# Recurrent input of a two-layer decoder trunk: three of four turns with tokens stationary, turned through memory

**Profile.** One profiled execution on the slowest core, in us unless ns is written; L12 is line 12 of the kernel. 1 busy time (PEld: TensorE's weight loads), 2 busy tenths in 40 slices (PEclk: granted clock), 3 DMA queues, 4 the chain that ended last, 5 costly groups with the idle time before them and its releaser, 6 DMA issues.

```text
span 2082.7 us, 27784 instructions
## 1 busy us (share of the span) xinstructions
PE 2075.3 (100%) x9566; PEld 1730.7 (83%) x9566; DVE 1268.0 (61%) x1247; ACT 969.6 (47%) x1164; POOL 21.3 (1%) x16
## 2 busy tenths in 40 slices
PE   9999999999999999999999999999999999999999
PEld 8898888888888888888888888888888888888887
DVE  6869666665554565555756565775655555555565
ACT  5596455443444443443644444454434434444442
POOL 0000010000000000000100000010000000000000
PEclk9999999999999999999999999999999999999999
DMA  7565758766766766776566667667667766766763
GB/s 258 194 202 189 234 181 258 247 203 201 241 220 185 241 224 202 212 240 191 179 210 203 211 218 234 200 206 250 222 212 212 241 205 208 236 218 224 241 213 121
DMA packets 243003, 447.13 MB, mean 215 GB/s; under 512 B 18400, under 2 KB 47328, under 8 KB 241888
## 3 DMA queue, kind: packets, MB, share of 16 engines
q1 hardware_dynamic: 237008, 436.73, 66.3%
q10 hardware_dynamic: 5904, 9.18, 1.4%
HBM read 419.63 MB, written 18.87 MB: 211 GB/s over the span
## 4 chain that ended last, share of the span: by engine, by line
PE 97%; DVE 1%; ACT 1%; issue 1%; DMA 0%; SPq 0%; DVEq 0%; ACTq 0%
PE ps L465 88%; PE ps L456 4%; PE ps L453 2%; PE ps L598 1%; DVE gate L1134 0%; PE ps L636 0%; PE ps L645 0%; DVE wl L1055 0%; DMA f<-in_x_dram 0%; ACT wh L759 0%; ACT gate L803 0%; PE ps L563 0%; PE ps L564 0%; PE ps L565 0%; DVE hid L1142 0%
## 5 line engine op out<-in xcount | busy, mean ns | idle before, releaser
L1055 DVE TENSOR_TENSOR wl<-wst,wh 128x1024 fp32r<-128x1024 f32 x742 | 886.4, 1219 | 373.6 <-ACT wh L759 370.9
L759 ACT ACTIVATE wh<-wst 128x1024 fp32r<-128x1024 f32 x742 | 770.2, 1059 | 686.5 <-PE ps L465 407.1
L465 PE MATMUL ps<-wh,xin 128*128 128x512 f32 x2816 | 756.1, 390 | 0.0
L465 PE MATMUL ps<-wh,hid 128*128 128x512 f32 x2560 | 695.8, 390 | 0.0
L465 PEld LDWEIGHTS ps<-wh,xin 128*128 128x128 f32 x2816 | 527.8, 188 | 108.8
L465 PEld LDWEIGHTS ps<-wh,hid 128*128 128x128 f32 x2560 | 479.5, 188 | 98.7
L465 PE MATMUL ps<-wl,xin 128*128 128x512 f32 x1408 | 433.5, 389 | 0.0
L465 PE MATMUL ps<-wl,hid 128*128 128x512 f32 x1280 | 404.6, 389 | 0.0
L465 PEld LDWEIGHTS ps<-wl,xin 128*128 128x128 f32 x1408 | 264.3, 188 | 54.9
L465 PEld LDWEIGHTS ps<-wl,hid 128*128 128x128 f32 x1280 | 240.3, 188 | 50.0
L456 PE MATMUL ps<-xin,wh 128*128 128x512 f32 x512 | 177.0, 396 | 0.0
(11 more groups left out here) (123 smaller groups left out, 562.9 us busy)
## 6 DMA issues: line engine op xcount, KB each, us to landing
wst<-in_mlp_w_dram SPq DMA_DIRECT2D x512, 512.0 KB, 4.8
wst<-in_moba_w_qkv_dram SPq DMA_DIRECT2D x96, 512.0 KB, 4.8
wst<-in_rg_w_in_dram SPq DMA_DIRECT2D x62, 512.0 KB, 4.4
wst<-in_rg_w_out_dram SPq DMA_DIRECT2D x32, 512.0 KB, 4.9
sq_by_quad<-f SPq DMA_DIRECT2D x128, 128.0 KB, 2.6
f<-sq_by_quad SPq DMA_DIRECT2D x32, 512.0 KB, 4.9
wst<-in_moba_w_out_dram SPq DMA_DIRECT2D x32, 512.0 KB, 4.9
f<-in_x_dram SPq DMA_DIRECT2D x8, 256.0 KB, 6.9
```

Of the source, the lines that this page charges most:

```text
L465: return pe.matmul(dst, src[:, c, part, a * P:(a + 1) * P], (wl if low else wh)[:, s, w], start=(c == 0 and part + low == 0), stop=(c == N ...
L759: act.activation(wh[:, off % SPLITS, :], wst[:, slot, :], ACT.Copy).then_inc(wh_done, 1)
L1055: dve.tensor_tensor(wl[:, off % SPLITS, :], wst[:, off % STAGE, :], wh[:, off % SPLITS, :], ALU.subtract).then_inc(wl_done, 1)
```

**Starting point.**

| what | value |
|---|---|
| median of 3 runs | 2084.79 us (2084.64 to 2085.05) |
| the profiled execution's own time | 2084.47 us |
| its span in the trace | 2082.7 us |
| TensorE busy | 2075.3 us (100%) |
| VectorE busy / ScalarE busy | 1268.0 us (61%) / 969.6 us (47%) |
| chain of waits: share of TensorE | 97% |
| high part of a block, ScalarE, L759 | 1059 ns each |
| low part of a block, VectorE, L1055 | 1219 ns each |
| TensorE's granted clock, whole span | 1.0 of full speed |

**Task.**

```python
D_MODEL = 2048; SEQ = 256; DEPTH = 2; CONV_WIDTH = 4
def _rglru_mixer(x, w_in, conv_w, conv_b, gate_a_w, ...):
    gate, u = jnp.split(x @ w_in, 2, axis=-1)
    u = lax.conv_general_dilated(u, conv_w[:, None, :], ...) + conv_b      # causal, 4 wide, per channel
    ub = u.reshape(bsz, seqlen, LRU_BLOCKS, LRU_BLOCK_W)
    r = jax.nn.sigmoid(jnp.einsum("bsnw,nwv->bsnv", ub, gate_a_w) + gate_a_b)
    i = jax.nn.sigmoid(jnp.einsum("bsnw,nwv->bsnv", ub, gate_x_w) + gate_x_b)
    ...                                                                      # a, b from r, i, lambda
    _, h = lax.associative_scan(_linear_recurrence_combine, (a, b), axis=1)
    return (jax.nn.gelu(gate) * h) @ w_out
# layer 0: this mixer, LayerNorm, MLP, LayerNorm; layer 1: attention, LayerNorm, MLP, LayerNorm
```

**Change tried.** Turns 0 to 2 of `u` hold tokens stationary: each uses two banks (0 and 1, 2 and 3, 0 and 1) and gives tokens in the partitions. ScalarE evicts each half in an order sorted by quarters of partitions, SyncE stores it to `sq_by_quad` and loads it back between two weight loads, and VectorE turns it in 32x32 blocks into `u3`. Turn 3 is as before, in banks 4 to 7. The orders of ScalarE and VectorE change with it: five blocks are split before the turning and the start of the convolution, and the last step of a turn's convolution comes after the turn's last split.

```diff
+U_TOKEN = NG - 1
+U_TURN = 5
...
+        u_out = f3[:, 0:1024].rearrange("p (q n) -> p q n", q=GROUP)
+        u_quad = f3[:, 1024:2048].rearrange("p (i n) -> p i n", i=GROUP)
...
-            with sp.Fori(1, NG) as t:
-                load_turn(w_in, D + t * COLS, B_U + t * BLOCKS)
+            def u_through(t):
+
+                def store():
+                    sp.wait_ge(u_evict, HALVES * (t + 1))
+                    for i in range(GROUP):
+                        sp.dma_start(to_quad[i], u_out[i * 32:(i + 1) * 32, :, :]).then_inc(u_stored, 16)
+
+                def back():
+                    sp.wait_ge(u_stored, (t + 1) * (16 * GROUP))
+                    sp.dma_start(u_quad, by_quad.rearrange("p (i n) -> p i n", i=GROUP)).then_inc(u_back, 16)
+                return {2: store, 3: back}
+
+            for t in range(1, NG):
+                load_turn(w_in, D + t * COLS, B_U + t * BLOCKS, u_through(t - 2) if t >= 2 else {})
             for gb in range(BLOCKS):
+                if gb in (2, 3):
+                    u_through(U_TOKEN - 1)[gb]()
...
-            between = {k - 1: lambda k=k: input_pair(k) for k in range(2, BLOCKS)}
-            turn(xin, 0, B_U, R_X, {**between, BLOCKS - 1: parameters}, halved=True)
+            for kb in range(BLOCKS):
+                if kb == BLOCKS - 1:
+                    parameters()
+                elif kb:
+                    input_pair(kb + 1)
+                pe.wait_ge(pair_ready, R_X + kb + 1)
+                if kb < 2:
+                    pe.wait_ge(first_lo[kb], 1)
+                else:
+                    pe.wait_ge(wl_done, B_U + kb + 1)
+                for c in range(kb * KCH, (kb + 1) * KCH):
+                    if c in (1, 3):
+                        pe.wait_ge(wl_done, B_U + kb + 1)
+                    for part, low in ((0, 0), (1, 0), (0, 1)):
+                        for a in range(HALVES):
+                            mm = token_step(xin, 0, a, c, part, low)
+                mm.then_inc(mm_done, 1)
+            token_turn(xin, 2, B_U + BLOCKS, R_X)
+            pe.wait_ge(psum_free, T_U + 1)
+            token_turn(xin, 0, B_U + 2 * BLOCKS, R_X)
             pe.wait_ge(prm_ready, 1)
-            turn(xin, 1, B_U + BLOCKS, R_X)
-            pair(xin, B_U + 2 * BLOCKS, R_X, T_U + 2)
+            turn(xin, 1, B_U + 3 * BLOCKS, R_X)
...
+            def take_u(t, b):
+                act.wait_ge(mm_done, b + BLOCKS)
+                if t:
+                    act.wait_ge(psum_free, T_U + t)
+                for a in range(HALVES):
+                    by_part = u_out.rearrange("p q (c a r) -> p a c q r", c=GROUP, a=HALVES)[:, a]
+                    by_col = ps[:, 2 * (t % 2) + a, :].rearrange("p (c q r) -> p c q r", c=GROUP, q=GROUP)
+                    act.activation(by_part, by_col, ACT.Copy).then_inc(u_evict, 1)
+
             for t in range(NG):
                 b = B_U + t * BLOCKS
+                splits(b, t, AHEAD if t else BLOCKS, AHEAD + U_TURN)
+                if t == 1:
+                    act.wait_ge(sp_abs, 1)
+                    act.activation(small[:, 1, :], small[:, 0, :], ACT.Exp, scale=-1.0).then_inc(sp_exp, 1)
                 if t:
-                    splits(b, t, AHEAD, AHEAD + 1)
                     conv_start(t - 1)
-                    splits(b, t, AHEAD + 1, AHEAD + CONV)
-                    if t == 1:
-                        act.wait_ge(sp_abs, 1)
-                        act.activation(small[:, 1, :], small[:, 0, :], ACT.Exp, scale=-1.0).then_inc(sp_exp, 1)
+                splits(b, t, AHEAD + U_TURN, LATE)
+                if t < U_TOKEN:
+                    take_u(t, b)
+                else:
+                    take_hl(1, b, u3[:, t * GROUP:(t + 1) * GROUP, :], hl_copied)
+                if t:
                     conv_hi_part(t - 1)
-                splits(b, t, AHEAD + CONV if t else BLOCKS, LATE)
-                take_hl(t % 2, b, u3[:, t * GROUP:(t + 1) * GROUP, :], hl_copied)
                 splits(b, t, LATE)
             conv_start(NG - 1)
...
+            def turn_u(t):
+                dve.wait_ge(u_back, 16 * (t + 1))
+                dve.transpose(u3[:, t * GROUP:(t + 1) * GROUP, :].rearrange("p c (a i t) -> p i (c a) t", a=HALVES, t=32),
+                              u_quad.rearrange("p i (b r) -> p i b r", r=32)).then_inc(psum_free, 1)
+
             for t in range(NG):
                 b = B_U + t * BLOCKS
                 if t:
-                    splits(b, AHEAD, AHEAD + 1)
+                    splits(b, AHEAD, AHEAD + U_TURN)
+                    turn_u(t - 1)
+                    (lambda: None, softplus_start, softplus_series, lambda: None)[t]()
                     for k in range(1, CONV):
-                        splits(b, AHEAD + k, AHEAD + k + 1)
+                        if k < CONV - 1:
+                            splits(b, AHEAD + U_TURN + k - 1, AHEAD + U_TURN + k)
                         conv_step(t - 1, k)
-                    splits(b, AHEAD + CONV, AHEAD + CONV + 1)
-                    conv_lo(t - 1)
-                    splits(b, AHEAD + CONV + 1, LATE)
                 else:
                     softplus_abs()
                     splits(b, BLOCKS, LATE)
-                (lambda: None, softplus_start, softplus_series, lambda: None)[t]()
-                add_hh(t % 2, u3[:, t * GROUP:(t + 1) * GROUP, :], hl_copied, t + 1).then_inc(psum_free, 1)
+                if t == U_TOKEN:
+                    add_hh(1, u3[:, t * GROUP:(t + 1) * GROUP, :], hl_copied, 1).then_inc(psum_free, 1)
                 splits(b, LATE)
+                if t:
+                    conv_lo(t - 1)
```

More of the change, by code:

```diff
@@ L159, in build_trunk @@
         prm_loaded = sem("prm_loaded")
+        u_evict = sem("u_evict")
+        u_stored = sem("u_stored")
+        u_back = sem("u_back")
         wh_done = sem("wh_done")
@@ L431, in _, with turn @@
             by_twos = [(n, low) for m in range(0, GROUP, 2) for low in range(2) for n in (m, m + 1)]
-            def turn(src, half, b, ready, between={}, halved=False):
+            def turn(src, half, b, ready):
                 dst = banks(half)
                 for kb in range(BLOCKS):
-                    if kb in between:
-                        between[kb]()
                     pe.wait_ge(pair_ready, ready + (kb + 1))
[L442 to L445, removed]
+                    pe.wait_ge(wl_done, b + kb + 1)
                     for c in range(kb * KCH, (kb + 1) * KCH):
-                        if halved and c in (1, 3):
-                            pe.wait_ge(wl_done, kb + 1)
                         s = c // KCH % SPLITS
@@ L499, in last_token_turn @@
                         mm.then_inc(ln_half, 1)
[L501 to L504, removed]
             def input_pair(k):
@@ L1216, in _ @@
                 splits(b, off, LATE)
-                add_hh(t % 2, acc[:, t * GROUP:(t + 1) * GROUP, :], hl_copied, T_G + t + 1)\
+                add_hh(t % 2, acc[:, t * GROUP:(t + 1) * GROUP, :], hl_copied, T_G - U_TOKEN + t + 1)\
                     .then_inc(psum_free, 1)
```

**Forecast.** TensorE was taken as busy throughout, but a 24.7 us loop against its 22 us turn delays the gates. The sum, 13.5 us late including the 1.1 us saving, was taken as 12.5: 2097.3 us, range 2089 to 2103; slower 0.80.

**After the run.** Change in run time: +0.62%.

| what | before | after |
|---|---|---|
| median | 2084.64 us (2083.59 to 2085.05, 5 runs) | 2096.91 us (2096.87 to 2098.66, 5 runs) |
| span of the profiled execution | 2082.7 us | 2095.1 us |
| chain of waits: TensorE / VectorE / DMA | 97% / 1% / 0% | 95% / 2% / 1% |

The ratio after to before is 1.0062 (95% interval 1.005 to 1.0074): slower by 12.3 us. It was forecast at 2097.3 us.

The account below looks back on a forecast made before the run.

Parts of the forecast that it names:

- The saving: TensorE's turns: token-stationary 21.8 us against weight-stationary 22.2 us, so three turns save 0.4 us each, 1.1 us in all.
- the strongest way to the other side: Loads and engines run closer together, loop fits a turn, only the saving left: 2083.7 us; faster 0.05, same 0.15.
- The loop: Late split, load, splits, turning, convolution: 14 us plus 10.7 us, 24.7 us against TensorE's 22; turnings about 55, 80, 104.5 us.
- The gates: Gate products: first part waits some 4 us, second 6 us more, third 2.6 us, starting near 124.6 instead of 111.1 us.
- The total: Whole kernel: 13.5 us late with the saving counted in; being derived, taken as 12.5 us.
- Nothing gives it back: After the gates' third part: nothing later in the kernel recovers the 13.5 us.

**Why the prediction was right, and where a step of it was off.**

The outcome in one line: the change makes the kernel 12.3 us slower (2084.64 to 2096.91 us, ratio 1.0062, interval 1.005 to 1.0074) because VectorE turns the result of the third token-stationary turn (in 32x32 blocks, the turning) only at 102.88 us, and the last of the gate products follows that turning by 32.64 us, in five of the six variants that have one within 0.01 us. The kernel before ends its gates at 123.11 us, so the third turning would have to start by about 90.5 us. Two things make it late: the tail of the convolution (its last passes and the split of its result), which stands ahead of the split that frees a weight slot, and the trip through memory (store and load back) in SyncE's queue. With the tail moved between the next turn's splits and the trip left out (the values of `u` are then wrong), the turnings come at 51.3, 70.8 and 90.2 us and the kernel takes 2084.18 us: the loss is gone with the lateness.

The time hangs on the third turning in every variant that has one. All starts, us, in the profiled executions; the median is that of all runs:

| kernel | turnings | addition of turn 3 | last gate product | span | median |
|---|---|---|---|---|---|
| before | none | 102.95 | 123.11 | 2082.7 | 2084.6 |
| with the change | 55.00, 78.55, 102.88 | 114.34 | 135.52 | 2095.1 | 2096.9 |
| change, last split before two convolution passes | 54.2, 77.1, 99.76 | 112.36 | 133.45 | 2093.1 | 2095.2 |
| change, TensorE kept busy ahead of the gates | 54.1, 78.4, 104.01 | 115.47 | 136.65 | 2096.2 | 2098.4 |
| change, no trip through memory | 51.42, 75.42, 100.47 | 111.93 | 133.11 | 2092.6 | 2092.3 |
| change, convolution's tail later | 54.00, 75.98, 97.50 | 108.96 | 130.14 | 2089.6 | 2092.0 |
| both of the last two | 51.27, 70.77, 90.22 | 101.69 | 122.87 | 2082.4 | 2084.2 |

From the third turning to the addition of turn 3 (VectorE's last step on the fourth turn's result) it is 11.46 or 11.47 us in five of the six (12.6 in the one with one split more between them), and from the addition to the last gate product 21.18 us in five and 21.09 in the sixth. The chain runs over VectorE and ScalarE: the third group's convolution, its high part, two splits and the start of the fourth group's convolution, then the sigmoids of the gates' first part, for which the third part of the gates waits. In the changed kernel ScalarE works through this without a break from 114.45 to 123.7 us, and the third part starts at 123.77. Nothing that TensorE did in between altered these distances. With the tail alone moved, the third turning at 97.50 us came ahead of the end of the fourth turn and the first part of the gates waited for nothing, and still the kernel took 2092.00 us: it is not enough that the turning is done before TensorE has finished the turns.

Point by point:

- **The saving.** Forecast: 0.4 us a turn, 1.1 us for three (three times 0.4 is 1.2). With no wait left in the turns (both edits) the gates begin at 98.22 us instead of 99.64, so 1.4 us. Right in kind and nearly in size, but it does not reach the end: the third part of the gates then waits 1.2 us for the sigmoids, the last gate product is only 0.24 us sooner, and the kernel takes 2084.18 us, ratio 1.0000 (0.999 to 1.0009). So the outcome that was named as the strongest way to the other side, no bank waited for and only the saving left, does not show even with the whole loss gone.
- **The loop.** Forecast: late last split, load into its slot, splits, turning, convolution, last split again, 24.7 us against a turn of 22, with turnings done near 55, 80 and 104.5 us. Measured in the changed kernel: 23.55 and 24.33 us apart, turnings done at 56.2, 79.8 and 104.1 us. Of the loop's two pieces, the one from a turning's end to the end of the last split was forecast at 14 us and took 13.7 and 13.6, the one from there to the end of the next turning was forecast at 10.7 and took 9.9 and 10.7. The two weight loads ahead of the second turning go at 69.93 and 72.20 us, each within 0.1 us of the end of the low part (VectorE's piece of a split) of the block that held the slot, four blocks before. The mechanism is right; the first turning was 1.2 us later than forecast and the first distance about as much shorter, so that the third turning comes out within 0.4 us in part by luck.
- **The gates.** Forecast: the first part waits some 4 us, and the third starts near 124.6 us instead of 111.1. Measured: an idle 3.6 us, and 123.77 us instead of 111.62, as the third part of the kernel before started half a microsecond later than the prediction took it to. The second part was to wait 6 us and the third 2.6; they stood idle only 2.8 and 0.7 us, since the products ran longer at the lower clock, for which the prediction had no term. It did no harm, because the starts are set by the chain above: the second part began at 115.60 us where the sum said 104.5 + 11.8 = 116.3, and from the end of the addition to the third part it was 8.2 us where the sum had 5.7 + 2.6.
- **The total.** The sum gave 13.5 us and the forecast took 12.5, with no step behind the one us taken off. In the traces the last gate product is 12.4 us later and the span as much longer: the third part came 0.8 us sooner than said, the baseline was 0.5 us later, and 0.3 us more arose in the last two parts. So the mechanism and the sum's size to a microsecond are earned; that 2097.3 us falls within 0.4 us of 2096.91 is luck.
- **Nothing gives it back.** This was right: from the last gate product to the end it is 1959.6 us before and after.
- **Where it was too simple.** The prediction named the loop through the convolution's tail as what spaces the turnings, and the trip as what delays the first. The runs show two limits, one under the other. Moving the tail alone brought back 4.9 us (2092.00), leaving out the trip alone 4.6 us (2092.28), both together 12.7 us (2084.18). With the tail moved the turnings are still 22.0 and 21.5 us apart, because in SyncE's queue the weight load that the turning needs stands behind the return load, which waits for the store to land (that weight load goes at 68.39 us, some 3 us after it could). Only without either are they 19.5 us apart. Leaving out the trip alone doesn't shorten the distance (24.0 and 25.05 us), as the tail then holds it.
- **The order without the turning.** With weights stationary and only the new order, the kernel took 2086.29 us, ratio 1.0009 (0.9999 to 1.0018). In that kernel the convolution starts from an addition made in the turn before (at 61.92 us, while VectorE's passes over its result begin at 77.7); in the changed one it starts from a turning that itself waits for five splits, and there the order is dear.

**The strongest rival in the trace, the clock.** Behind the two longer waits the granted clock fell to the lower level: 0.50 over 104 to 110 us, that is 1.2 instead of 2.4 GHz, with gate products 0.213 us apart instead of 0.119, some 2.6 us more over that stretch; the second time it fell at about 117 us, behind the wait of 2.8 us. With products of ones put into the first wait, the clock stayed at 1.00 there and the kernel took 2098.42 us (ratio to before 1.0069, 1.0052 to 1.0086), no less: the faster first part waited 5.4 us instead of 2.8 us for the addition. The slow products ran in time that was lost anyway. The second slow stretch was not taken out by itself, but with the tail moved and the trip left out the clock is 1.00 throughout, and from the third turning to the last gate product it is 32.65 us, as with both slow stretches (32.64). The Trainium skill, in "TensorE: Matmul & The Clock Gate", section "What's actually happening", says that TensorE's clock has two states, 1.2 GHz when idle and 2.4 GHz when busy; this trace agrees, with 0.50 and 1.00 granted. The Trainium skill, in the same page's section "HAM oscillation — how this bites in real kernels", counts the throttled time of its kernel as a penalty of half its length; an estimate by that is about 3 us of gain for the kernel with the products of ones. It gained nothing, so here the measurement decides: the slow stretch cost nothing, as a later wait stood behind it.

**Why there is a trip at all.** The Trainium skill, in "VectorE: DVE Perf Modes", section "The three transpose paths", says that VectorE's transpose works in 32x32 blocks only and gives a grid of separately turned blocks. The kernel is built for this: the quarters of partitions are exchanged through memory, and VectorE's part is 1.24 us of each turning. No run here measures a turning of another kind.

Two of TensorE's waits, 1.4 us in the third turn and the 3.6 us ahead of the gates, are for a count that goes up with the turning, although ScalarE's copy had emptied these banks long before (the last one by 84.8 us). No run lets TensorE go on at the copy. By the chain above it would not bring the time back: with the tail moved, the gates' wait was gone and 7.4 us of loss remained.

What stays open: whether the trip, kept but issued from a queue that holds no weight loads, would let the turnings come 19.5 us apart, which no run tried; and why weight loads of the same size, ahead of the third turning, took 4.9, 5.65 and 6.2 us to land in three executions (with the change, without the trip, and with the products of ones), which moves that turning and with it the time by as much.

**What to carry to other kernels.**

A change that shortens the busiest engine's work by a tenth of a per cent can lose ten times that by where its new step stands in the programs of the other engines. With few load slots, every slot closes a loop: the last thing done with a block, the load into its slot, the splits, and whatever the order puts between; add up that loop and compare it with the period of the busiest engine, on each engine and in the DMA issue queue, and cut it in all of them, since cutting it in one only shows the next limit. When an idle stretch is followed by a slow clock, ask what is waited for behind it before counting the slow stretch as a cost. To see how late a step may be, measure the fixed distance from it to the next point that both kernels share, and count back from there; the end of the busiest engine's work before it is not the limit.

**What the runs showed of the hardware that was not expected.**

Issuing the four store pieces of 128 KB took SyncE about 2 us (1.97 us for 4) and the return another 0.3 to 0.5 us, in a queue where a weight load takes 0.4 to 0.5 us, so that the trip costs issue time and, more, the wait for the store in front of the next weight load (the return waited from 65.3 to 68.0 us in the kernel with the tail moved). Weight loads of 512 KB that the turnings waited for landed 4.1 to 6.2 us after their issue; in the changed kernel the DMA engines were busy throughout while the load of 4.9 us was on its way (share 1.02 over 96 to 100 us, 364 GB/s). And the two losses were far from adding up: 4.6 and 4.9 us alone, 12.7 us together.
